# Gate projection and first output projection placed between the steps of a state-space scan

## The edit

The gate projection leaves the front and is cut into 12 pieces (four column blocks, three tiles), run by `gate_turn` between the steps of tile 0's scan (`GATE_TURNS`); ACT and DVE take each piece one step later. The output projection of tile 0 is cut into eight parts and runs between steps 9 to 15 in banks 6 and 7 (`OUT_TURNS`); its residual add and norm stand at steps 12 and 15, and the queries begin in step 16. Pool's wait before the first gather is for the last gated group and its squares instead of the end of all scan work. In phase 1 the first 36 blocks are v rows, and no picks of tile 1 stand in phase 0. Side steps of phases 0, 1 and 4 are packed into the first 104, 152 and 192 blocks. The gains of four norms are applied by ACT as columns when the transposed rows are copied, not by DVE with a broadcast row; ten broadcast loads go.

```diff
-        def claim(pe, key):
-            b = turn[0] % ring[0]
-            turn[0] += 1
+        def claim(pe, key, at=None):
+            b = turn[0] % ring[0] if at is None else at
+            turn[0] += at is None
...
-        plan_project("z", I["in_blocks"], KD, D_INNER)
         for n in range(CONV_DIM // 512):
             for half in range(2):
                 plan_weight(("xbc", n, half), I["in_blocks"][D_INNER // 512 + n, half])
+        plan_project("z", I["in_blocks"], KD, D_INNER)
...
-        LEAD = 6
+        LEAD = (6, -36, 6, 6, 6, 6, 6)
...
-                if j == nv or (i < nu and (i - LEAD) * nv <= j * nu):
+                if j == nv or (i < nu and (i - ahead) * nv <= j * nu):
...
-        SIDE_STEPS = (LATE_STEPS + EARLY_PICKS, select_steps(1) - EARLY_PICKS + select_steps(2), chain_steps(0), chain_steps(1), chain_steps(2), 11, 11)
+        SIDE_STEPS = (LATE_STEPS, select_steps(1) + select_steps(2), chain_steps(0), chain_steps(1), chain_steps(2), 11, 11)
+        SPREAD = (104, 152, 192, 192, 192, 192, 64)
...
+        GATE_TURNS = {-1: ((0, 0),), 0: ((0, 1), (0, 2)), 1: ((1, 0),), 2: ((1, 1), (1, 2)), 3: ((2, 0),),
+                      4: ((2, 1), (2, 2)), 5: ((3, 0),), 6: ((3, 1),), 7: ((3, 2),)}
+        OUT_TURNS = {9: ((0, 0), (0, 1)), 10: ((0, 2),), 11: ((0, 3),), 12: ((1, 0),), 13: ((1, 1),), 14: ((1, 2),), 15: ((1, 3),)}
...
-            upto = lambda k: SIDE_STEPS[ph] * k // PHASE_LEN[ph]
+            upto = lambda k: min(SIDE_STEPS[ph], SIDE_STEPS[ph] * k // min(SPREAD[ph], PHASE_LEN[ph]))
...
+            def gate_tile(n, t):
+
+                acc = claim(pe, ("z", n, t))
                 for half in range(2):
                     w = weight(pe, ("z", n, half), ("z", n, 2))
+                    for k in range(4):
+                        kk = half * 4 + k
+                        for c in range(1 if t < 2 else 2):
+                            out, cols = (acc, w[:, k, :]) if t < 2 else \
+                                (acc[64 * c:64 * c + 64, 0:256], w[:, k, 256 * c:256 * c + 256])
+                            mm = pe.matmul(out, uT[:, kk, OFF[t]:OFF[t] + ROWS[t]], cols, start=(kk == 0), stop=(kk == KD - 1))
+                mm.then_inc(*full(("z", n, t)))
+
+            def gate_turn(n):
+                for piece in GATE_TURNS.get(n, ()):
+                    gate_tile(*piece)
...
-            gate_block(0)
-
-            for n in range(1, 4):
-                gate_block(n)
-
...
             def after_sample_turn(g):
 
                 if g == 0:
-                    out_block(1)
-                if g == 1:
                     pe.wait_ge(*sk_in.at(0))
                     norm_transposes("ffn0", (0,))
-                if 1 <= g < 5:
-                    first_queries(g - 1)
-                if g in (2, 3, 5):
-                    first_scores((0, 1, None, 2)[g - 2])
+                if g in (1, 2):
+                    first_scores(g - 1)
+                if g < 4:
+                    first_queries(g)
+                if g == 5:
+                    first_scores(2)
...
             scan_front(0, 0)
+            gate_turn(-1)
             for n in range(3 * GROUPS):
+                if n == GROUPS:
+                    ring[0] = 6
                 if n + 1 < 3 * GROUPS:
                     scan_front(*divmod(n + 1, GROUPS))
                 scan_back(*divmod(n, GROUPS))
+                gate_turn(n)
                 if n % GROUPS == 0 and n > 0:
                     turn_rows(n // GROUPS - 1)
+                for piece in OUT_TURNS.get(n, ()):
+                    out_part(*piece)
                 if n == 2 * GROUPS - 1:
-                    out_block(0)
+                    ring[0] = NB
...
                 if ph == 0:
                     yield from both(late(), first_select())
-                    for _ in range(EARLY_PICKS):
-                        next(second_select)
-                        yield
                 elif ph == 1:
-                    yield from second_select
+                    yield from select(0, 1)
                     yield from select(0, 2)
...
+                    if key in GAIN_COLUMNS:
+                        act.wait_ge(columns_in.sem, 16)
+                        for j in range(4):
+                            k = 4 * half + j
+                            ins = act.activation(uT[:, k, OFF[t]:OFF[t] + ROWS[t]], bank[:, 128 * j:128 * j + ROWS[t]], ACT.Copy,
+                                                 scale=gain_columns[:, GAIN_COLUMNS[key], k:k + 1])
...
-                    advance(early_picks, (3, 3, 2, 2, 2)[g - 3])
+                if g >= 2:
+                    advance(early_picks, 2)
...
+                if n == 12:
+                    add_to_h("out", 0, 0, 0)
+                if n == 2 * GROUPS - 1:
+                    add_to_h("out", 0, 0, 1)
                 if g == GROUPS - 1:
                     scale_rows(t)
+                if n == 2 * GROUPS - 1:
+                    norm("ffn0", FFN_SLOT, (0,))
...
-            pool.wait_ge(*dve_done.at("scan_over"))
+            pool.wait_ge(*dve_done.at(("gated", 2, GROUPS - 1)))
+            pool.wait_ge(*act_done.at(("gsq", 2, GROUPS - 1)))
```

More of the change, by code:

```diff
@@ L328, in phase_blocks @@
             nv = BLOCKS[UNITS[ph - 1][1]] if ph > 0 else 0
+            ahead = LEAD[ph]
             i = j = 0
             while i < nu or j < nv:
-                if j == nv or (i < nu and (i - LEAD) * nv <= j * nu):
+                if j == nv or (i < nu and (i - ahead) * nv <= j * nu):
                     yield "u", ph, i
@@ L380, in build @@
         LATE_STEPS = 10 + 5 + 9
-        EARLY_PICKS = 2 + 5 * 2
-        SIDE_STEPS = (LATE_STEPS + EARLY_PICKS, select_steps(1) - EARLY_PICKS + select_steps(2), chain_steps(0), chain_steps(1), chain_steps(2), 11, 11)
+        SIDE_STEPS = (LATE_STEPS, select_steps(1) + select_steps(2), chain_steps(0), chain_steps(1), chain_steps(2), 11, 11)
+        SPREAD = (104, 152, 192, 192, 192, 192, 64)
         SEL = 11328
@@ L451, in build @@
         angles = small[:, 1136:1184].rearrange("p (t c f) -> p t c f", t=3, c=2)
+        gain_columns = small[:, 1208:1240].rearrange("p (n k) -> p n k", n=4)
+        GAIN_COLUMNS = {"kv": 0, "mix1": 1, "ple0": 2, "ple1": 3}
         last_u, last_h, last_gain = u[:, 2, 0:512], u[:, 2, 512:1024], u[:, 0, 512:1024]
@@ L455, in build @@
         LAST_PROJ_AT = BLOCKS[2] - 6
-        PLE_SLOT, KV_SLOT, MIX_SLOT, FFN_SLOT = 0, 1, 0, 1
+        PLE_SLOT, FFN_SLOT = 0, 1
         sum_banks = (banks[:, 6, :], banks[:, 7, :])
@@ L477, in build @@
         angles_in = signal("angles_loaded")
+        columns_in = signal("gain_columns_loaded")
         masks_in = signal("masks_loaded")
@@ L590, in project_block @@
                             mm.then_inc(*full((key, n, t)))
-            def gate_block(n):
-                acc = {t: claim(pe, ("z", n, t)) for t in ALL}
+            def gate_tile(n, t):
+                acc = claim(pe, ("z", n, t))
                 for half in range(2):
                     w = weight(pe, ("z", n, half), ("z", n, 2))
[L597 to L605, removed]
+                    for k in range(4):
[8 more added lines that the diff above has]
+                    gate_tile(*piece)
             pe.wait_ge(*cst_in.at("cst"))
@@ L736, in first_scores, with out_part @@
                 scores(0, 0, [q])
[L738 to L747, removed]
+            def out_part(n, part):
+                if part == 0:
+                    claim(pe, ("out", n, 0), 6 + n)
+                bank = banks[:, 6 + n, :]
+                pe.wait_ge(*freed(("yT", 0, part)))
+                w = weight(pe, ("out", n, part), ("out", n, 0) if part == 3 else ("read", "out", n, part))
+                for k in range(4):
+                    kk = part * 4 + k
+                    mm = pe.matmul(bank, uT[:, kk, 0:128], w[:, k, :], start=(kk == 0), stop=(kk == 15))
+                mm.then_inc(*(full(("out", n, 0)) if part == 3 else part_read.mark(("read", "out", n, part))))
             def after_sample_turn(g):
                 if g == 0:
-                    out_block(1)
-                if g == 1:
                     pe.wait_ge(*sk_in.at(0))
                     norm_transposes("ffn0", (0,))
-                if 1 <= g < 5:
-                    first_queries(g - 1)
-                if g in (2, 3, 5):
-                    first_scores((0, 1, None, 2)[g - 2])
+                if g in (1, 2):
[4 more added lines that the diff above has]
+                    first_scores(2)
             for q in range(6):
@@ L1127, in late @@
                 yield
-            second_select = select(0, 1)
             def first_select():
@@ L1211, in _ @@
             sp.dma_start(small[:, 1136:1184], I["angles"]).then_inc(angles_in.sem, 16)
+            sp.dma_start(small[:, 1208:1240], I["gain_columns"]).then_inc(columns_in.sem, 16)
             sp.dma_start(a_bc, I["ssm_a_log"].to_broadcast([128, 32])).then_inc(vec_in.sem, 16)
@@ L1216, in _ @@
```

(74 more changed lines are left out.)

## The program it belongs to

```python
def mamba_mixer(u, ...):
    zxbcdt = u @ w_in                       # gate z: 2048 columns; xbc: 4096; dt: 32
    ...
    xbc = jax.nn.silu(xbc)                  # after the causal convolution
    y, h = ssd_scan(xs, dt, a, bm, cm, h0)  # chunks of 128 tokens, state carried on
    y = y + d_skip[:, None] * xs
    y = y.reshape(b_, t_, D_INNER) * jax.nn.silu(z)
    ...                                     # normalised per group of 256
    return y @ w_out, new_buf, h

def peer(u, w_query, sub_keys, expert_u, expert_v):
    q = (xb @ w_query).reshape(blk, 8, 2, 128)
    s = jnp.einsum('thcd,ckd->thck', q, sub_keys)
    top_s, top_i = lax.top_k(s, 16)         # per half of the key
    ...                                     # top 16 of the 256 sums: idx, gate = softmax
    act = gelu(einsum('td,thkd->thk', xb, expert_u[idx]))
    return einsum('thk,thkd->td', gate * act, expert_v[idx])
```

## Where the time went without the edit

| what | value |
|---|---|
| median of three executions | 2432.05 us (2423.39 to 2432.37) |
| profiled execution, its time / its span | 2429.1 / 2427.3 us |
| PE busy / DVE busy / POOL busy | 1730.7 / 1569.3 / 1344.8 us |
| indirect gathers | 1280, 671.17 MB |
| all DMA | 859.09 MB, mean 354 GB/s over the span |

### Its profile

The page is one execution under the profiler, slowest core; times in us unless marked ns, Lnnn a source line. Parts: engine busy times, 40 slices in busy tenths (PEclk is TensorE's granted clock), DMA queues, the critical chain, the costliest instruction groups (busy, mean ns, idle before and its releaser), DMA issues.

```text
span 2427.3 us, 22858 instructions
## 1 busy us (share of the span) xinstructions
PE 1730.7 (71%) x7437; PEld 749.2 (31%) x7437; DVE 1569.3 (65%) x3812; ACT 260.9 (11%) x628; POOL 1344.8 (55%) x1496
## 2 busy tenths in 40 slices
PE   7999799395306666768788676886666767556678
PEld 4577658234300010023235222452113422001112
DVE  2388777999798757752554899877775645733311
ACT  2133211001000000001111111110011100000000
POOL 0011653266547777765565456665555665577774
PEclk9999899697756676688789886888777988799999
DMA  4331257399979999999999999999999999999997
GB/s 163 119 124 70 95 194 257 112 411 421 420 269 410 418 419 420 418 409 421 421 397 420 421 418 399 398 420 419 419 417 420 418 420 423 388 419 420 420 419 293
DMA packets 218536, 859.09 MB, mean 354 GB/s; under 512 B 25265, under 2 KB 27377, under 8 KB 202417
## 3 DMA queue, kind: packets, MB, share of 16 engines
q0 software_dynamic: 184320, 671.17, 68.4%
q1 hardware_dynamic: 34096, 186.46, 19.4%
HBM read 845.26 MB, written 12.17 MB: 353 GB/s over the span
## 4 chain that ended last, share of the span: by engine, by line
POOL 24%; DMA 15%; DVE 11%; issue 10%; PE 9%; ACT 0%; POOLq 0%; DVEq 0%; ACTq 0%
POOL arena L2491 24%; DMA arena<-peer_v,arena 11%; DVE arena L2137 4%; DMA arena<-peer_u,arena 4%; PE banks L1073 3%; PE banks L881 3%; DVE arena L1951 1%; DVE arena L1948 1%; PE banks L916 1%; PE banks L559 1%; PE banks L934 1%; PE banks L990 1%; DVE arena L1955 0%; DVE u L1818 0%; PE banks L1189 0%
## 5 line engine op out<-in xcount | busy, mean ns | idle before, releaser
L2137 DVE SCALAR_TENSOR_TENSOR arena<-arena,banks 128x1024 f32<-128x1024 f32 x640 | 764.1, 1219 | 480.2 <-DMA arena<-peer_u,arena 473.3
L1073 PE MATMUL banks<-arena 128*32 128x512 f32 x2560 | 723.4, 737 | 430.2 <-DMA arena<-peer_v,arena 423.8
L2491 POOL DMA_INDIRECT arena<-peer_u,arena x640 | 608.4, 951 | 381.9 <-issue 187.6
L2491 POOL DMA_INDIRECT arena<-peer_v,arena x640 | 610.4, 954 | 339.8 <-issue 174.6
L1073 PEld LDWEIGHTS banks<-arena 128*32 128x32 f32 x2560 | 93.2, 118 | 936.8 <-DMA arena<-peer_v,arena 776.4
L881 PE MATMUL banks<-wring,uT 128*128 128x512 f32 (+3 forms) x448 | 199.6, 590 | 2.9 <-DMA wring<-ple_gate_blocks 2.9
L559 PE MATMUL banks<-cst,arena 128*128 128x128 f32 (+2 forms) x349 | 60.7, 327 | 150.4 <-DVE arena L2153 91.8
L635 PE MATMUL banks<-uT,wring 128*128 128x320 f32 x512 | 139.1, 433 | 0.0
L2424 POOL COPY arena<-arena 128x3 f32<-128x3 f32 x32 | 6.1, 190 | 205.5 <-ACT arena L1416 205.5
L881 PEld LDWEIGHTS banks<-wring,uT 128*128 128x128 f32 (+1 forms) x448 | 73.2, 172 | 135.4 <-issue 128.2
L635 PEld LDWEIGHTS banks<-uT,wring 128*128 128x128 f32 x512 | 96.7, 190 | 39.8 <-issue 0.4
(11 more groups left out here) (270 smaller groups left out, 1870.3 us busy)
## 6 DMA issues: line engine op xcount, KB each, us to landing
wring<-query_blocks SPq DMA_DIRECT2D x40, 1024.0 KB, 8.5
wring<-in_blocks SPq DMA_DIRECT2D x24, 1024.0 KB, 6.8
wring<-q_blocks SPq DMA_DIRECT2D x18, 1024.0 KB, 10.9
wring<-out_blocks SPq DMA_DIRECT2D x16, 1024.0 KB, 8.2
wring<-ple_gate_blocks SPq DMA_DIRECT2D x12, 1024.0 KB, 8.2
arena<-peer_u,arena POOLq DMA_INDIRECT x640, 12.2
arena<-peer_v,arena POOLq DMA_INDIRECT x640, 8.5
out_sample_ssm<-arena SPq DMA_DIRECT2D x16, 512.0 KB, 3.7
```

The costliest lines, as they stand in the source:

```text
L1073: mm = pe.matmul(sums(t, at, half), place_of(t, at), rows_buf[:, k, half * 512:(half + 1) * 512], start=at < spots(t), stop=False, skip_gr ...
L2137: dve.scalar_tensor_tensor(rows_buf[:, k, :], rows_buf[:, k, :], 1.0, u_now, ALU.mult, ALU.mult, accum_out=pact[:, n % 2, at:at + 1]).then ...
L2491: pool.indirect_dma_start(rows_buf[:, k, :], None, tables[kind], bass.IndirectOffsetOnAxis(ap=rows, axis=0))\
```

## Timing with the edit

Faster: a run takes 1.4% less time than it did.

| | before | after |
|---|---|---|
| median of the timed executions | 2430.81 us (4, 2423.39 to 2432.37) | 2395.82 us (4, 2391.47 to 2401.19) |
| span of the profiled execution | 2427.3 us | 2395.3 us |
| all DMA | 859.09 MB | 853.87 MB |
| first gather issued | 482.0 us | 472.0 us |

The ratio is 0.9863, 95% interval 0.9834 to 0.9892: 35 us faster by the medians. The forecast was 2376 us, that is 55 us faster.

The account below looks back on a forecast made before the run. From about 490 us the DMA, at about 420 GB/s, was taken to bound the kernel. 2432 us less 30 (earlier gathers), 18 (hole) and 12 (bytes), plus 4 (new waits), gave 2376 us, between 2350 and 2406.

Parts of the forecast that it names:

- The bound: From about 490 us to the end, DMA bounds the kernel, moving gathers and weights at about 420 GB/s.
- The start: Ahead of the gather stretch: the first gathers start about 30 us earlier.
- Front and first tile: Convolution to first tile's scan: scan comes 73.7 us forward, about 56 us of gate work lengthens it, 18 us remain.
- Second tile: Second tile's scan: the output projection, 27.8 us of PE, costs it perhaps 15 us.
- Sample steps: Sample turns after the second tile: they open directly with queries and shorten by an estimated 25 us.
- Pool: At the scan's end: Pool waits less before the gathers, perhaps 2 us.
- The hole: Near 700 us: gathers wait for second-tile picks, 22 us lost; 36 value gathers put first bring 18 us back.
- The bytes: In the DMA-saturated stretch: ten broadcast gain loads of 512 KB go, 5.2 MB, worth 12 us.
- New waits: Allowance for new waits, as in the phase with denser side steps: 4 us taken off the gain.

## Review

### Why the prediction was right in direction and 20 us too far

The kernel became 35 us faster because of what happens from 475 us on, where the DMA sets the pace at about 420 GB/s, and not because of the new place of the gate projection. With only the gather phases changed (value rows first in phase 1, the second tile's picks out of phase 0, side steps packed) it gained 20 us (ratio 0.9918, 0.9892 to 0.9944); with the column gains alone (ten loads of 512 KB fewer) 15 us (0.9939, 0.9914 to 0.9964); with Pool's earlier release alone (its first gather waits for the last gated group and not for the end of all scan work) 4.6 us (0.9981, 0.9966 to 0.9996); with the scan part alone (gate and output projection between the scan steps) nothing (0.9997, 0.9980 to 1.0014). Their product is 0.9836, the whole change 0.9863 (0.9834 to 0.9892).

**The bound.** The forecast took the gather stretch as bound by DMA, so that bytes, holes and the start add up. That was right: from 500 to 2375 us 62 of 75 windows of 25 us before, and 61 after, run at 415 GB/s or more. Booked at 420 GB/s, the 32.0 us between the profiled spans are 12.1 us of bytes and 19.9 us less time lost.

**The start: the step that failed.** The forecast let the gathers start 30 us sooner: 18 us left of the front, 15 lost in the second tile's scan, 25 won in the sample steps, 2 at Pool. Measured: the first gather came 10 us sooner (482.0 to 472.0 us), all but 0.3 us of it at Pool, and that filled 6.9 us of DMA time. The scan ended where it had (last step at 465.06 and 464.76 us). Term by term, from the multiplication by the gate that ends the last scan step of each tile (288.14, 332.56 and 465.06 us before), beside DVE's timeline of the kernel after (start us, length, engine, line, operation), which shows the same three products.

```profile
276.30 0.43 DVE L2081 TENSOR_TENSOR arena<-arena 128x256 f32<-128x256 f32 x1
...
337.42 0.42 DVE L2081 TENSOR_TENSOR arena<-arena 128x256 f32<-128x256 f32 x1
...
464.76 0.42 DVE L2081 TENSOR_TENSOR arena<-arena 64x256 f32<-64x256 f32 x1
```

- Front and first tile: 12 us won where 18 were forecast. The product of the first step came 64 us sooner (199.74 for 263.84 us), where the forecast had 73.7. From there to the tile's last step the scan took 76.6 us instead of 24.3, that is 52 us more, near the 56 forecast. PE is busy 25.00 of 25 us in it and DVE 9.04, with 71 us of gate products among the steps. With six eighths of these products left out (and the rest of the scan part kept), the tile's last step, the scan's end and the first gather all came 46.5 to 46.9 us sooner. So the gate's products take back most of these 52 us, and nothing behind the tile would have held up a lead.
- Second tile: 17 us lost, 15 forecast (44.4 us before, 61.1 after). With most of the gate's products left out it still took 61.6 us, so this loss has another cause; that it is the output projection placed there was not tried by itself.
- Sample steps: 5 us won where 25 were forecast (132.5 us before, 127.3 after). This is the term most out of size. The forecast saw DVE idle for half of the window at 375 us and took the steps as held by PE. But DVE was already busy 102.6 us of these 132.5 before, and 105.4 of 127.3 after: to win 25 us it would have had to do this in 107.5 with almost no idle time. From 425 us it is busy 24.00 of 25 us with picks and states, and before it was the same (DVE's is the third busy time of the row):

```profile
425.00:450.00 25.00, 9.16 (x90) 7.73 (x82) 23.98 (x75) 1.49 (x4) 9.92 (x10) 0.67 0.47 171
```

Also, the norm of the first tile's rows now stands on DVE at the end of the second tile, ahead of the first sample step (from 346.29 us; that step's own product, L1923, starts at 354.27). The first sample step's multiplication by the gate comes 19.8 us after the second tile's last one, where it came 14.3 us after; the other seven steps took 107.5 us for 118.2. PE's timeline of the kernel after shows PE waiting 7.57 us for L1923 (in brackets the idle time and its releaser):

```profile
346.31 0.66 PE L567 MATMUL banks<-cst,arena 128*128 128x128 f32 x4 [1.97 <-DVE arena L1935]
354.54 1.12 PE L567 MATMUL banks<-cst,arena 128*128 128x128 f32 x4 [7.57 <-DVE arena L1923]
```

- Pool: 10 us where 2 were forecast; the first gather is now held by the store of the last sample state (10.79 us of idle), not by VectorE.

**The hole: right in size, wrong in its remedy.** The forecast saw 22 us lost near 700 us and counted on 18 back; 23.1 came back. That picks and dot products share DVE, as it said, holds. But it said that gathers waited for picks and that 36 value gathers put first would give the picks time. With that order alone the hole stayed at 21.5 us and the time did not change (1.0007, 0.9995 to 1.0018). What Pool waited for were row slots, held by dot products: between 640 and 760 us the profile puts 29.7 us of its waits down to them (31.6 with the order alone, 13.2 with all of the phases changed). They came late because pick steps of the next tile, twelve in all, stood between them. In the kernel before, DVE's timeline (dot products stand in L2137, picks in the lines between) and two of Pool's gathers show it:

```profile
699.04 1.22 DVE L2137 SCALAR_TENSOR_TENSOR arena<-arena,banks 128x1024 f32<-128x1024 f32 x1
...
700.90 0.76 DVE L1948 MAX8 arena<-arena 128x8 f32<-128x256 f32 x2
...
704.25 0.42 DVE L1951 FIND_INDEX8 arena<-arena 128x8 uint32<-128x256 f32 x1
704.71 1.22 DVE L2137 SCALAR_TENSOR_TENSOR arena<-arena,banks 128x1024 f32<-128x1024 f32 x1
...
715.07 1.22 DVE L2137 SCALAR_TENSOR_TENSOR arena<-arena,banks 128x1024 f32<-128x1024 f32 x1
```

```profile
691.71 0.94 POOL L2491 DMA_INDIRECT arena<-peer_u,arena  x1 [2.97 <-DVE arena L2137]
...
698.25 0.94 POOL L2491 DMA_INDIRECT arena<-peer_u,arena  x1 [1.86 <-DVE arena L2137]
```

The last of the first unit's 128 dot products began at 715.07 us before, at 689.72 with the phases changed alone, and at 682.04 after. So the hole closed when, besides the order, the picks left and the remaining side steps were packed ahead of the last blocks. Which of these two counts for how much was not tried apart.

**The bytes: right.** 12 us forecast from ten loads of 512 KB, 12.1 us booked, 9 to 21 us timed alone. The Trainium skill says on the page "DMA: Bandwidth & Descriptors", section "Issuing engines are not separate DMA queues", that DMAs started by different engines run on the same 16 DMA engines and interleave. The runs agree: with loads that SP issued taken away, the stretch paced by the gathers that Pool issues became shorter, by 9 to 21 us.

**New waits: undersized.** 4 us were taken off, 10.4 us more than before were lost between 1000 and 2200 us. One of the dips stands at 1325 us (304 GB/s in 25 us); ahead of it DVE waits for the close of a unit's value sums:

```profile
1315.04 0.69 DVE L2185 COPY h<-banks 128x512 f32<-128x512 f32 x1 [27.07 <-PE banks L1093]
```

The like wait was 23.1 us long before, with no dip behind it (421 GB/s). It was 23.9 us with the phases alone (406 GB/s in the window that follows), 25.5 with the scan part alone (360) and 26.0 with the column gains alone (351): in these five executions the dip is the deeper the longer this wait. The whole stretch lost 19.4 us with the phases alone, 21.0 with the gains alone and 12.9 with the scan part alone, for 16.7 before, one execution each. No part alone brought the whole loss, and its cause stays open.

By the profiled spans, then, the start gave 23 us less than forecast (7 us of DMA time for 30), and the new waits took 6 us more. The hole gave 5 us more than forecast, by another remedy than the one named; that this made up for part of the shortfall is luck.

### What to carry to other kernels

Moving an engine's work into another stage pays only by the idle time of that engine there: compare the work with the idle time of the steps that receive it, and then ask which engine holds the stage that follows. Before a stage is forecast to shrink, add up the busy time of each engine over the whole stage and not over one window of it. Where one shared resource (here the DMA) bounds everything behind a point, book the gain as start, bytes and holes: the sum closes by its making and says where to look, and a part run alone says why. A wait named after a dot product may be caused by what stands between the dot products in that engine's stream, so try the order and the load of that stream apart.

### What the runs showed of the hardware

Two sources and one source differ on VectorE. The norm that multiplies by a gain row and a column and the one that multiplies by a column alone, 128 x 1024 float32 in most of them, in the kernel after (ns shortest/median/longest, first and last start):

```profile
L1835 DVE SCALAR_TENSOR_TENSOR u<-h,small,gain x9: 1275/1283/1286, 12.2 to 1892.8; 128x1024 f32<-128x1024 f32 x6, 64x1024 f32<-64x1024 f32 x3
```

```profile
L1829 DVE TENSOR_SCALAR u<-h,small x11: 741/752/776, 1020.7 to 2307.9; 128x1024 f32<-128x1024 f32 x8, 64x1024 f32<-64x1024 f32 x3
```

The form without the row takes 752 ns for 1283. The Trainium skill's page "VectorE: DVE Perf Modes", section "The perf-mode tier table (the rule you actually need)", puts float32 `tensor_scalar` in SBUF in the 2x mode and `tensor_tensor` in 1x. The form with the row is a `scalar_tensor_tensor`, which reads two tensors as well; the trace agrees in kind, with a factor of 1.7. What the shorter form was worth in the kernel's time, no run here separates from the loads that went with it.

The mean granted clock was 1.00 (2.4 GHz) in the first tile's scan with PE busy 25.00 of 25 us, and 0.87 in the window at 275 us of the same stage before, with 15.62 of 25.
